# A hybrid decoder step: eight vector loads moved to the head of the sync queue, and the first feature tile's products reordered

**Profile.** The page is one execution under the profiler, slowest core; times in us unless marked ns, Lnnn a source line. Parts: engine busy times, 40 slices in busy tenths (PEclk is TensorE's granted clock), DMA queues, the critical chain, the costliest instruction groups (busy, mean ns, idle before and its releaser), DMA issues.

```text
span 1217.4 us, 23170 instructions
## 1 busy us (share of the span) xinstructions
PE 1181.8 (97%) x9550; PEld 1139.7 (94%) x9550; DVE 794.5 (65%) x1271; ACT 537.9 (44%) x954; POOL 224.6 (18%) x223
## 2 busy tenths in 40 slices
PE   7999999999999999899999999999999999999995
PEld 6999999999889999899999998589999999999995
DVE  5777885577888978944445356335885895894423
ACT  5444544544555778522244235434542542543321
POOL 4000007455112376600010036001000000000000
PEclk9999999999999999999999999999999999999998
DMA  7423234334342977343326359614233323304221
GB/s 241 129 69 103 70 94 144 110 103 116 98 146 82 286 210 229 100 145 100 106 103 243 104 178 342 242 36 151 93 101 108 102 73 104 103 0 156 70 70 71
DMA packets 146089, 156.12 MB, mean 128 GB/s; under 512 B 6954, under 2 KB 135150, under 8 KB 145693
## 3 DMA queue, kind: packets, MB, share of 16 engines
q1 hardware_dynamic: 118864, 126.89, 32.2%
q10 hardware_dynamic: 24976, 17.22, 4.9%
q0 software_dynamic: 2160, 10.74, 2.4%
HBM read 138.74 MB, written 16.75 MB: 128 GB/s over the span
## 4 chain that ended last, share of the span: by engine, by line
PE 91%; DVE 5%; ACT 1%; issue 1%; DMA 1%; POOL 0%; SPq 0%; DVEq 0%; ACTq 0%
PE slot L439 50%; PE slot L2381 15%; PE aux L2412 6%; PE slot L2412 3%; PE slot L2217 3%; PE aux L2012 2%; PE aux L2004 1%; PE aux L2277 1%; PE aux L2003 1%; DMA w_raw<-in_w_in 1%; PE slot L2325 1%; PE aux L1944 1%; PE aux L2078 1%; PE slot L2183 1%; PE slot L2334 1%
## 5 line engine op out<-in xcount | busy, mean ns | idle before, releaser
L439 PE MATMUL slot<-a_hi,w_hi 128*128 128x260 f32 x1392 | 292.3, 291 | 0.0
L439 PE MATMUL slot<-a_hi,w_lo 128*128 128x260 f32 x1392 | 280.0, 283 | 0.0
L439 PE MATMUL slot<-a_lo,w_hi 128*128 128x260 f32 x1392 | 279.3, 282 | 0.0
L417 ACT ACTIVATE w_hi<-w_raw 128x1024 fp32r<-128x1024 f32 x124 | 131.1, 1057 | 260.0 <-PE slot L439 223.1
L424 DVE TENSOR_TENSOR w_lo<-w_raw,w_hi 128x1024 fp32r<-128x1024 f32 x95 | 119.2, 1255 | 180.4 <-ACT w_hi L417 180.4
L439 PEld LDWEIGHTS slot<-a_hi,w_hi 128*128 128x128 f32 x1392 | 215.5, 189 | 8.8 <-issue 8.3
L439 PEld LDWEIGHTS slot<-a_lo,w_hi 128*128 128x128 f32 x1392 | 214.2, 188 | 0.0
L439 PEld LDWEIGHTS slot<-a_hi,w_lo 128*128 128x128 f32 x1392 | 214.2, 188 | 0.0
L2381 PE MATMUL slot<-b_hi,w_hi 128*128 128x260 f32 x512 | 103.2, 283 | 0.0
L2381 PE MATMUL slot<-b_hi,w_lo 128*128 128x260 f32 x512 | 103.2, 283 | 0.0
L2381 PE MATMUL slot<-b_lo,w_hi 128*128 128x260 f32 x512 | 103.0, 283 | 0.0
(11 more groups left out here) (454 smaller groups left out, 2479.2 us busy)
## 6 DMA issues: line engine op xcount, KB each, us to landing
w_raw<-in_w_in SPq DMA_DIRECT2D x32, 1024.0 KB, 5.8
w_raw<-in_w_up SPq DMA_DIRECT2D x16, 1024.0 KB, 5.4
w_raw<-in_w_down SPq DMA_DIRECT2D x10, 1024.0 KB, 5.0
sring<-in_state_ssm SPq DMA_DIRECT2D x16, 512.0 KB, 4.7
out_ssm_sample<-sring ACTq DMA_DIRECT2D x16, 512.0 KB, 5.5
w_raw<-in_w_ssd_proj SPq DMA_DIRECT2D x8, 1024.0 KB, 5.0
cache<-in_cache_mem_k SPq DMA_DIRECT2D x8, 1024.0 KB, 8.9
cache<-in_cache_mem_v SPq DMA_DIRECT2D x8, 1024.0 KB, 7.9
```

Of the source, the lines that this page charges most:

```text
L417: nc.scalar.activation(w_hi[:, t % 2], w_raw[:, t // 2 % 2, :, t % 2 * P:t % 2 * P + P], ACT.Copy).then_inc(hi_ready, 1)
L439: last = nc.tensor.matmul(slot[t % 2][:, h, 0:HALF], w[:, t % 2, k, :], act[:, k, h * HALF:(h + 1) * HALF], start=(start and k == 0 and n ...
```

**Old kernel.**

- median of 3 runs: 1218.69 us
- profiled execution's own time: 1219.09 us
- its span: 1217.4 us
- TensorE matmul busy: 1181.8 us (97%)
- VectorE, ScalarE, GpSimd busy: 65%, 44%, 18%
- granted TensorE clock, mean: 0.994
- chain that ended last, by engine: PE 91%, DVE 5%, ACT 1%, issue 1%, DMA 1%

**Reference program.**

```python
def layer(x, conv_buf, ssm0, pool_buf, mem_k, mem_v, start_pos, p):
    u = rmsnorm(x, p['norm_mix'])                # (520, 1024) here
    proj = u @ p['w_in']                         # (1024, 8224)
    z = proj[..., :OFF_XBC]
    xbc = proj[..., OFF_XBC:OFF_DT]
    dt_raw = proj[..., OFF_DT:OFF_POOL]
    ...
    ya, new_conv, new_ssm = ssd_branch(z, xbc, dt_raw, conv_buf, ssm0, ...)
    yb, new_pool = pool_branch(pu, pool_buf, start_pos, p['pool_w'], p['pool_scale'])
    merged = jax.nn.sigmoid(ga) * (ya @ p['w_ssd_proj']) + jax.nn.sigmoid(gb) * yb
    x = x + merged @ p['w_o']
    x = x + cross_attn(rmsnorm(x, p['norm_x']), mem_k, mem_v, p['w_xq'], p['w_xo'])
    hmid = rmsnorm(x, p['norm_mlp']) @ p['w_up']
    x = x + jnp.square(jax.nn.relu(hmid)) @ p['w_down']
    return x, new_conv, new_ssm, new_pool
```

**Modification.** The eight loads of small vectors, 88 KB in all, are issued from the sync engine, ahead of the tokens, where GpSimd issued them. In the first feature tile TensorE waits for the high activations of each k only; for k = 0 it does both products with high activations first, then the dt products, then the product with low activations. For later k the wait for `a_lo` stands between the dt products of the high and of the low part.

```diff
@@ block.sync
+            for n, name in enumerate(("norm_mix", "norm_x", "norm_mlp", "norm_final", "pool_scale")):
+                src = a[name] if name == "norm_final" else a[name][0]
+                sp.dma_start(vr1[8 * n:8 * n + 8, :], src.rearrange("(k p) -> k p", p=P)).then_inc(vec_in, 16)
+            sp.dma_start(vr1[40:56, :], a["ssd_norm"][0].rearrange("(k p) -> k p", p=P)).then_inc(vec_in, 16)
+            sp.dma_start(vr2[0:96, :], a["conv_w"][0].rearrange("w (k p) -> (w k) p", p=P)).then_inc(vec_in, 16)
+            sp.dma_start(vr2[96:120, :], a["conv_b"][0].rearrange("(k p) -> k p", p=P)).then_inc(vec_in, 16)
             for c in range(NCH):
                 sp.dma_start(x_tok[:, c, :], a["x_prompt"][0, c * P:(c + 1) * P, :]).then_inc(x_in[c], 16)
@@ block.gpsimd: the same eight loads, issued as pool.dma_start, are gone
@@ block.tensor
             pe.wait_ge(dtw_parts, 2)
             for k in range(KT):
-                if k in U_LO_POOL:
-                    pe.wait_ge(pool_lo_p, U_LO_POOL.index(k) + 1)
-                else:
-                    pe.wait_ge(u_ready, k // 2 + 1)
+                pe.wait_ge(uh_ready, k + 1)
+                if k == 0:
+                    pe.wait_ge(lo_ready, 1)
+                    pe.wait_ge(evacuated[0], 1)
+                    for n, w in enumerate((w_hi, w_lo)):
+                        for h in range(2):
+                            nc.tensor.matmul(slot[0][:, h, 0:HALF], w[:, 0, 0, :], a_hi[:, 0, h * HALF:(h + 1) * HALF],
+                                             start=(n == 0), stop=False)
                 for n, u in enumerate((a_hi, a_lo)):
+                    if n == 1:
+                        if k in U_LO_POOL:
+                            pe.wait_ge(pool_lo_p, U_LO_POOL.index(k) + 1)
+                        else:
+                            pe.wait_ge(u_ready, k // 2 + 1)
                     for h in range(2):
                         last = nc.tensor.matmul(aux[0:2 * HEADS, 2 + h, 0:HALF], dtw_two[:, k, :], u[:, k, h * HALF:(h + 1) * HALF],
                                                 start=(k == 0 and n == 0), stop=(k == KT - 1 and n == 1))
                 if k == KT - 1:
                     last.then_inc(dt_mm, 1)
-                gemm(pe, 0, a_hi, a_lo, kts=range(k, k + 1))
+                if k == 0:
+                    for h in range(2):
+                        nc.tensor.matmul(slot[0][:, h, 0:HALF], w_hi[:, 0, 0, :], a_lo[:, 0, h * HALF:(h + 1) * HALF],
+                                         start=False, stop=False)
+                else:
+                    gemm(pe, 0, a_hi, a_lo, kts=range(k, k + 1))
             pe.wait_ge(dt_b, 1)
```

More of the change, by code:

```diff
@@ L619, in _ @@
                                     pattern=[[1, P]], channel_multiplier=-1).then_inc(consts, 1)
[L621 to L626, removed]
             pool.wait_ge(xtr_evac, 6)
```

**Outcome.** About level: a run takes 0.17% more time than it did.

| | before | after |
|---|---|---|
| median, 19 runs each, on the same chips | 1218.57 us (1217.12 to 1219.96) | 1220.93 us (1219.24 to 1221.68) |
| profiled execution's own time | 1219.09 us | 1219.24 us |
| its span | 1217.4 us | 1217.4 us |
| TensorE matmul busy | 1181.8 us | 1181.8 us |
| granted TensorE clock, mean | 0.994 | 0.997 |

The ratio of the times is 1.0017, 95% interval 1.001 to 1.0023: slower, by 1.2 to 2.8 us; the ratio itself makes it 2.1 us, the medians 2.36 us.

The account below looks back on a forecast made before the run. TensorE was taken to bound the kernel, so its start on the first feature tile matters. Issues cost 3.5 us, less 0.5 from ScalarE's loads and 0.3 from the new order: 2.7 us later, 1221.4 us, range 1219.2 to 1223.2.

Parts of the forecast that it names:

- TensorE's wait for the vectors: Opening: TensorE waits 1.35 us until 12.29 us, off the path, since ScalarE's weight split waits until 14.38 us for weights.
- Eight issues: Sync queue, ahead of tokens and weights: eight load issues delay the chain to the first product by 3.1 to 4.3 us, say 3.5.
- the way out that the prediction named: Sync queue: issues of a few hundred bytes at about 0.2 us each, 1.6 us of shift less 0.8, giving 1219.5 us.
- That 0.5 us would come back: ScalarE's queue: its small loads pass before the bulk stream instead of within it, estimated to give back 0.5 us.
- That tokens and weights move by the same amount: Opening: tokens, weights and the whole chain to the first product move later by the eight issues' time, say 3.5 us.
- What the new order gives: First feature tile: only two dt products move ahead of the wait for GpSimd's last low part, about 0.3 us gained.
- almost 1 us: First feature tile: TensorE begins without the low activations, almost 1 us sooner relative to the chain.
- The sum: Whole kernel: 3.5 - 0.5 - 0.3 = 2.7 us later, with nothing behind the opening absorbing it.
- the other two: Opening gains: 0.5 us from ScalarE's earlier small loads and 0.3 us from two dt products moved ahead.
- the smaller chance: Whole kernel: time within 0.2% of before, chance 0.39, against 0.54 for slower by over 0.2%.

**Why the prediction was right.**

The main cause of the 2.1 to 2.4 us is the late start of the token loads. On the sync queue the eight vector loads pass first, the first token load is issued at 4.05 us instead of 0.83, and all that follows from tokens and weights is late: ScalarE begins to split the first weights into a high and a low part at 16.08 us in one trace of the change and at 16.78 us in a second, instead of 14.38. With only the loads moved the ratio to the kernel before was 1.0023; with the loads issued behind the tokens it was 0.9997; and with no load in front, only a wait that put the first token load at 3.91 us, it was 1.0017, as for the whole change.

One table joins all traces. From the start of ScalarE's first weight split onwards the opening takes a fixed time that depends on the order of the first tile alone:

| kernel traced | token issue | split starts | second tile starts | between | ratio of the kernel's times |
|---|---|---|---|---|---|
| before | 0.83 us | 14.38 us | 29.77 us | 15.39 us | 1 |
| loads moved, old order | 4.04 us | 16.90 us | 32.29 us | 15.39 us | 1.0023 |
| new order, loads on GpSimd | 0.83 us | 13.87 us | 29.03 us | 15.16 us | 0.9994 |
| whole change, loads behind tokens | 0.83 us | 14.18 us | 29.33 us | 15.15 us | 0.9997 |
| whole change, first trace | 4.05 us | 16.08 us | 31.23 us | 15.15 us | 1.0017 |
| whole change, second trace | 4.04 us | 16.78 us | 31.94 us | 15.16 us | the same |
| whole change, TensorE kept busy | 4.04 us | 16.88 us | 32.05 us | 15.17 us | 1.0019 |
| new order, a wait ahead of the tokens | 3.91 us | 17.41 us | 32.58 us | 15.17 us | 1.0017 |

The split itself is not that steady: with the tokens issued at 0.83 us it began at 13.87, 14.18 and 14.38 us. So a shift read from one pair of traces is good to about half a microsecond, and the ratios say which shift is real.

Point by point:

- TensorE's wait for the vectors (1.35 us, until 12.29 us) was said to be off the path, since the first weights landed later. That was right: the wait is gone after the change, and the kernel is slower.
- Eight issues were put at 3.1 to 4.3 us, say 3.5. They took 0.28 to 0.46 us each, with 0.04 to 0.06 us between them, and moved the first token load by 4.05 - 0.83 = 3.22 us. A load of 4 to 48 KB did cost nearly what a token block of 512 KB costs to issue (0.39 to 0.53 us before); the way out that the prediction named, 0.2 us for each, did not come.
- That 0.5 us would come back, since ScalarE's small loads now pass ahead of the tokens, was an estimate without a row behind it. With only the loads moved the kernel was 2.4 us slower by the medians and 2.8 us by the ratio, so 0.4 to 0.8 us of the 3.22 came back: the size is right. The reason is not shown. It fits that ScalarE's 128 KB load of the dt weights landed 2.5 to 2.6 us after its issue in the late traces instead of 8.7, but no run changed that load.
- That tokens and weights move by the same amount was wrong. The first tokens came 4.1 us later in the first trace of the change and 5.0 us later in the second (9.03 and 9.91 us against 4.90). In the second trace the weights were issued 3.07 us later (5.86 against 2.79 us) and landed about 2.4 us later. Before, ScalarE waited 1.79 us for the weights; with the late tokens that wait is gone, since its work on the tokens now ends about when the weights land. The prediction had only the weights on this path.
- What the new order gives was put at 0.3 us, the two dt products that pass GpSimd's last low part. It is 15.39 - 15.16 = 0.23 us, with traces of the same order within 0.02 us of each other. TensorE starts its first product about 0.7 us earlier relative to the split, where the prediction had almost 1 us, and loses most of that again at the low parts: in the first trace of the change its last wait for GpSimd is 0.31 us long, against 0.18 before.
- The sum was 3.5 - 0.5 - 0.3 = 2.7 us, and nothing behind the opening was to absorb it. With only the loads moved the second tile starts 2.52 us later and the times differ by 2.4 to 2.8 us; with the whole change it starts 2.17 us later in the second trace, and the times differ by 2.1 us by the ratio and 2.36 us by the medians. So nothing was seen to be absorbed. By the terms, the issues were put 0.3 us too large, and the other two are right as far as the runs resolve them. The ratio, 0.17%, lies just inside 0.2%, where the prediction had put the smaller chance, and its interval (0.10 to 0.23%) reaches both sides.

Two things stay open. In the first trace of the change the first weights had landed by 15.86 us and ScalarE came to them at 16.08 us, straight from its work on the tokens. In the other four traces with late tokens the landing and the split lie within 0.05 us of each other, and ScalarE shows no wait there; so it is not settled which of the two holds the split, and both come from the same late stream. And why the first token block, issued late, took 5.8 to 6.2 us to land in those four, against 4.0 us before and 4.9 in the first trace of the change, was not tried. It isn't the place of the vector loads ahead of the tokens, as the run with only a wait had the same (6.2 us); there the vector loads passed beside the tokens, on GpSimd's queue.

The Trainium skill, page "DMA: Bandwidth & Descriptors", section "Issuing engines are not separate DMA queues", says that transfers begun by the scalar, sync or gpsimd engine run on the same 16 DMA engines, and that issuing on several engines only saves issue time. The runs agree on the issue time: the eight issues, 3.22 us in all, are what this change spent, and on the one queue where it counted.

**What to carry to other kernels.**

On a queue that feeds the whole opening, count every issue ahead of the first large load at its measured duration (0.28 to 0.46 us here for loads of 4 to 48 KB), and put small loads behind the first large ones: here the same eight loads behind 2 MB of tokens cost nothing measurable (ratio 0.9997). A wait that the profile shows (1.35 us for the vectors) is worth only as much as the next wait that ends later leaves of it; look for that one first. And compare openings at one point that all traces share, since two single executions may hide the difference: here 1.46 us of the opening did not show in the spans, 0.64 us of it because the clock fell in one of them.

**What the runs showed of the hardware.**

In the second trace of the change the 128x128 transposes of the tokens took 421 ns (median, pipelined) after TensorE had stood idle for 5.94 us; the first eight took 1.98 us. When 24 other transposes (4.59 us) had run in that time, eight took 1.09 us. Idle time alone does not decide it: with the tokens issued at 0.83 us TensorE went to them almost without a wait, after 1 us of work on the sample rows, and the median was 273 ns in the kernel before but 421 ns with the new order and the loads on GpSimd. The clock column reads 1.00 in this stretch either way, so that TensorE's lower level is the reason is inferred from the durations. The Trainium skill, page "TensorE: Matmul & The Clock Gate", section "What's actually happening", says that the throttled state is the default and activity releases it; the durations fit that. The slow transposes cost nothing here: the ratio was 1.0019 with fast ones and 1.0017 with slow ones.

Near 506 us the granted clock fell to its lower level (0.51 of full over 2 us) behind a 1.97 us wait of TensorE in the execution before, and stayed at 1.00 behind the same wait in the one after; the pair of traces loses 0.64 us of its difference there (1.36 us just before it, where TensorE resumes at 505.25 and 506.61 us, and 0.72 us at the final norm).
